# One-hot products of a PEER layer, two groups of four in front of one block instead of one

**Profile.** The page is one execution under the profiler, slowest core; times in us unless marked ns, Lnnn a source line. Parts: engine busy times, 40 slices in busy tenths (PEclk is TensorE's granted clock), DMA queues, the critical chain, the costliest instruction groups (busy, mean ns, idle before and its releaser), DMA issues.

```text
span 1698.1 us, 31095 instructions
## 1 busy us (share of the span) xinstructions
PE 1685.6 (99%) x11357; PEld 1530.1 (90%) x11357; DVE 1236.4 (73%) x2436; ACT 920.0 (54%) x1449; POOL 382.4 (23%) x172
## 2 busy tenths in 40 slices
PE   9999999999999999999999999999999999999998
PEld 8897999899999999988888888868899988899997
DVE  6748749876555656578888887976689956769974
ACT  6568664555555555533334334585466645566653
POOL 1130077437777777400000000000000000000000
PEclk9999999999999999999999999999999999999999
DMA  7661665587777777777777896725555564445552
GB/s 309 198 235 38 199 198 170 197 229 216 216 216 214 211 216 218 244 244 240 241 243 238 284 324 204 266 88 206 186 173 195 193 202 143 162 149 195 188 204 72
DMA packets 120454, 346.56 MB, mean 204 GB/s; under 512 B 13328, under 2 KB 45200, under 8 KB 118928
## 3 DMA queue, kind: packets, MB, share of 16 engines
q1 hardware_dynamic: 118480, 336.70, 61.7%
q10 hardware_dynamic: 1856, 8.23, 1.4%
HBM read 321.03 MB, written 23.86 MB: 203 GB/s over the span
## 4 chain that ended last, share of the span: by engine, by line
PE 95%; ACT 2%; DVE 1%; issue 0%; DMA 0%; POOL 0%; ACTq 0%; DVEq 0%
PE banks L879 60%; PE bank L879 33%; PE bank L1287 1%; ACT wsplit L1694 0%; DVE wsplit L2161 0%; ACT probs L1846 0%; ACT H L1728 0%; PE banks L1287 0%; PE bank L934 0%; DMA X<-x 0%; ACT H L1734 0%; PE bank L1145 0%; PE banks L1096 0%; POOL wsplit L1671 0%; PE bank L946 0%
## 5 line engine op out<-in xcount | busy, mean ns | idle before, releaser
L879 PE MATMUL banks<-HT,wsplit 128*128 128x256 f32 (+2 forms) x3542 | 429.6, 282 | 1.3 <-POOL wsplit L1671 0.6
L879 PEld LDWEIGHTS banks<-HT,wsplit 128*128 128x128 f32 x3542 | 418.5, 188 | 10.3 <-issue 3.4
L1981 ACT ACTIVATE wsplit<-raw 128x1024 fp32r<-128x1024 f32 x252 | 266.6, 1058 | 212.5 <-PE banks L879 201.9
L879 PE MATMUL banks<-wsplit,wexp 128*128 128x512 f32 x1536 | 348.4, 389 | 0.0
L879 PEld LDWEIGHTS banks<-wsplit,wexp 128*128 128x128 f32 x1536 | 288.3, 188 | 59.7
L879 PE MATMUL bank<-HT,wsplit 128*128 128x256 f32 (+1 forms) x2694 | 322.2, 278 | 0.0
L879 PEld LDWEIGHTS bank<-HT,wsplit 128*128 128x128 f32 x2694 | 316.4, 188 | 0.0
L1671 POOL TENSOR_TENSOR wsplit<-raw,wsplit 128x1024 fp32r<-128x1024 f32 x114 | 275.0, 2412 | 119.2 <-ACT wsplit L1981 119.2
L1694 ACT ACTIVATE wsplit<-raw 128x1024 fp32r<-128x1024 f32 x146 | 154.3, 1059 | 96.0 <-PE bank L879 48.0
L2161 DVE TENSOR_TENSOR wsplit<-raw,wsplit 128x1024 fp32r<-128x1024 f32 x124 | 151.6, 1235 | 67.2 <-ACT wsplit L1694 66.0
L2744 DVE TENSOR_TENSOR wsplit<-raw,wsplit 128x1024 fp32r<-128x1024 f32 x128 | 156.1, 1219 | 6.0 <-ACT wsplit L1981 6.0
(11 more groups left out here) (333 smaller groups left out, 2021.0 us busy)
## 6 DMA issues: line engine op xcount, KB each, us to landing
raw<-weights SPq DMA_DIRECT2D x148, 512.0 KB, 3.7
raw<-expert_v SPq DMA_DIRECT2D x128, 512.0 KB, 3.6
raw<-expert_u SPq DMA_DIRECT2D x124, 512.0 KB, 4.2
raw1b<-weights SPq DMA_DIRECT2D x102, 512.0 KB, 4.1
raw1a<-weights SPq DMA_DIRECT2D x48, 512.0 KB, 4.2
HT<-acts_parked SPq DMA_DIRECT2D x124, 128.0 KB, 3.4
acts_parked<-act_e SPq DMA_DIRECT2D x62, 128.0 KB, 4.4
acts_parked<-ropeg SPq DMA_DIRECT2D x62, 128.0 KB, 4.2
```

The lines of the kernel that those rows point to most:

```text
L879: ins = pe.matmul(out, lhsT, rhs, start=start, stop=stop, **kw)
L1981: act.activation(wsplit[:, s, 0, :], src, ACT.Copy).then_inc(e_hi, 1)
```

**Starting point.**

| what | value |
|---|---|
| time, median of 3 runs | 1700.52 us (1700.25 to 1700.53) |
| the profiled execution's own time | 1699.94 us |
| its span | 1698.1 us |
| TensorE matmul busy | 1685.6 us, 99% |
| VectorE, ScalarE, GpSimd busy | 1236.4, 920.0, 382.4 us |
| granted TensorE clock, mean | 0.999 of full speed |
| chain that ended last | PE 95%, ACT 2%, DVE 1% |

**Task.**

```python
experts = jnp.take_along_axis(cand_idx, pos, axis=-1)   # i1 * 128 + i2
gates = jax.nn.softmax(vals, axis=-1)
...
    u = expert_u[ec]
    a = jnp.einsum('cd,chkd->chk', xc, u).astype(jnp.float32)
    w = (jax.nn.gelu(a) * gc).astype(xc.dtype)
    return jnp.einsum('chk,chkd->cd', w, expert_v[ec])
```

**Modification.**

`hot_block` gives both groups of a pair (0 and 1, 2 and 3, ...) the place of the even one. The 32 pairs stand 3 or 4 blocks apart (108 / 32 = 3.375 on average), each with eight products in a row on TensorE, two copies on ScalarE, and two turns of `gates_out` and `make_hots` on VectorE. No instruction is added or removed. The last pair stands in front of block 106, where group 63 stood in front of block 108.

```diff
         def hot_block(g):
 
-            return FIRST_HOT + g * HOT_SPAN // HOT_GROUPS
+            return FIRST_HOT + g // 2 * 2 * HOT_SPAN // HOT_GROUPS
 
         def hot_groups_at(m):
```

**Predicted.** TensorE alone was taken to bound the stretch from 362 to 712 us. From 1700.5 us, slow blocks add 5.5, the first pair's wait adds 0.8, saved seams take off 1.0: 1705.8 us, range 1700.8 to 1708.0.

**Outcome.** The edit hardly moved the run time (+0.36%).

| | before | after |
|---|---|---|
| time, median of 7 runs each | 1700.53 us (1700.07 to 1701.17) | 1706.32 us (1705.81 to 1707.55) |
| span of the profiled execution | 1698.1 us | 1704.5 us |
| granted TensorE clock, mean | 0.999 | 1.0 |

The ratio is 1.0036, 95% interval 1.0026 to 1.0045: slower by 5.8 us.

A forecast was written before the change was run, and what follows sets the result against it.

The forecast's parts named there:

- The blocks behind a pair turn slow: TensorE's blocks of 24 products behind each pair: about 50 blocks of 0.11 us turn slow, +5.5 us.
- The reason given for it: Mechanism unknown, but TensorE's block pace goes by how many groups have run or which bank pair was written last.
- The forecast's way to the other side: The longer run of products resets TensorE's pace to quick, all slow blocks turn quick: 1694.5 us; chance of faster 0.17.
- The wait at the first pair: Group 1, now behind group 0, waits until VectorE's write of its operand ends at 371.4 us: +0.8 us, once.
- The seams saved: On TensorE, 32 seams between a group and a block go away, 0.03 us each: -1.0 us.

**Why the prediction was right, and where its reasons were not.**

The change puts two groups of four one-hot products, a pair, in front of one block of 24 products, where each group had stood in front of a block of its own. The forecast was 1705.8 us, slower; the kernel took 1706.32 us, against 1700.53 before.

The main cause is the pace of TensorE in the blocks, not a wait. In the stretch of the one-hot groups TensorE alone makes up the chain of waits, but for one wait at the first pair, and the equal products of its blocks (256 columns, 128 rows, granted clock 1.00) follow each other at one of two steady paces: 113.4 or 117.9 ns, which makes 2.72 or 2.83 us for a block of 24. Before, 49 of the 104 blocks from block 8 on ran quick. After, none did: 49 blocks x 0.108 us = 5.3 us. Between the first one-hot product in front of block 8 and the end of the last block the traces show 5.2 us more (322.97 against 317.74).

**The blocks behind a pair turn slow: right, and in size.** The forecast had about 50 blocks of 0.11 us, 5.5 us. It took this from the chain of the kernel before, where the blocks behind even groups were quick, behind odd groups slow.

**The reason given for it was wrong.** The forecast said that it didn't know the mechanism, but that the pace goes by how many groups have run or by the bank pair written last. With the pairs shifted by one, so that each ended with an even group, the blocks stayed slow (8.48 us for 72 products) and the kernel took 1704.9 us where that reason wanted 1694; in the same kernel an odd group that stood alone left the last four blocks quick, 10.88 us instead of 11.31. With the odd group run first in each pair it took 1706.9 us; with the two bank pairs exchanged 1707.0, with the two weight buffers exchanged 1706.0. What decides is how many one-hot products stand in a row and which pace TensorE had before them. Four in a row switch it: slow to quick, quick to slow, which is why quick and slow had alternated group by group. Eight in a row leave it slow, whichever it was (29 times from slow; from quick it stands once in the counted stretch of a kernel, in front of block 8). With rows of four kept and the groups bunched with one block between them, the kernel took 1697.9 us, 2.6 us less than the kernel before beside it, as 71 blocks instead of 49 ran quick. With five products in each group, at the old places, all 104 blocks ran slow, and the kernel took 1712.9 us, where the 64 added products alone (0.12 us each) would have made it 1708.3. So the size of this term came out right partly by luck: the supposed rules and the true one agree on this change, that no block behind a pair is quick, and disagree on the others. The forecast's way to the other side, a longer row that resets the pace to quick, was half right: a row of eight does reset it, but to slow.

**The wait at the first pair: right.** The forecast had 0.8 us, because the second group's operand is ready only when VectorE's write ends. TensorE waited 0.9 us there and nowhere else in the stretch: the operands of later pairs were ready in time, as forecast. From start to start the wait cost 1.1 us, as the product that waited started 1133 ns behind the one ahead and the next one 223 ns behind it, instead of 120 each.

**The seams saved: wrong in size.** The forecast took off 1.0 us for 32 seams between a group and a block. A pair takes 0.96 us where two groups took 0.48 + 0.49 = 0.97, so at most 32 x 0.01 = 0.3 us was saved; the 5.3 us of the slower blocks against the 5.2 us that the stretch grew leave 0.1. The step had priced one-hot products in a row at the pace of the blocks, 113 ns; within a row most follow at 118 to 120 ns, so there was next to nothing in the seam to save.

One block went the other way, which the forecast left out: block 7 was slow before, behind a group of its own, and is quick after, as no group stands in front of it, -0.1 us. The sum as measured: 5.3 + 1.1 - 0.1 - 0.1 = 6.2 us. The traces show 6.2 us more from the first block to the last (348.67 against 342.45), and the medians lie 5.8 us apart.

What stays open is why. The traces show the paces and what switches them, not what in TensorE keeps them; rows of other lengths than four, five and eight were not run, nor was a row of five different products. The Trainium skill (TensorE: Matmul & The Clock Gate, "Back-to-back issue gap") gives about 262 cycles at the full clock for the gap of an isolated product of 256 columns, which is 109 ns as an estimate worked out from it, and says that in a stream of weight loads and products the spacing is set by both. The trace is in line with the second: every product here has its own weight load, and the blocks from block 8 on hold 113.4 or 117.9 ns, more than that 109; no run here shows what the weight load adds.

**What to carry to other kernels.**

Where one engine is saturated, compare the time of equal pieces of work along the chain of waits before and after every interruption: a pace that changes from piece to piece, without a wait, is worth as much as a wait, and a reordering that adds no instruction can lose or win it. A pattern found in one trace (quick behind even, slow behind odd) predicts well but names a cause badly, as everything that alternates fits it; break the alternation in one place before the cause is believed. Keep what is slipped between the blocks of a saturated TensorE as short as it was when its pace was measured, and measure again when its length changes.

**What the runs showed of the hardware.**

Equal TensorE products, 128 x 128 weights and 256 fp32 columns each, at a granted clock of 1.00 and with no wait, ran at two steady paces, 113.4 and 117.9 ns, which held for as long as the row of equal blocks went on (up to 96 products at 10.88 us, or 144 at 16.96 us). What tells them apart in these traces is what ran before. Four other products in a row (each with its own weights, into another bank) switched from either to the other, at all 60 places from block 8 on in each of two kernels; five at the pace of 117.9 ns left it there (60 times), and so did eight (29 times). From 113.4 ns, five and eight both led to 117.9, each at one place from block 7 on. For eight it was this one: at 390.33 us, in the changed kernel, a pair stands behind 73 products in 8.29 us and ahead of 96 in 11.31. One product divided into 24 and 232 columns also ended the slow pace: in the kernel before, blocks 1, 2, 3 and 5 started at 117 to 122 ns and ran at 113.4 ns behind it, and block 4, which was quick already, stayed so; block 0 alone, the first of the stretch, ran at 117.8 ns behind its own. In this kernel the difference between the paces is 0.108 us a block, 11 us between all 104 blocks quick and all slow.
